# A decoder layer on one core: the sparse attention of prompt and sample tokens as one stream of items

**Profiler page.** How to read it: one execution, slowest core, us unless ns; L and a number is a source line. 1 busy time by engine, 2 the same in 40 slices (tenths; PEclk the granted TensorE clock), 3 DMA queues, 4 the chain that set the end, 5 groups by cost and what they waited for, 6 DMA issues and landing times. The chain is left out here.

```text
span 3044.8 us, 53568 instructions
## 1 busy us (share of the span) xinstructions
PE 2761.1 (91%) x22092; PEld 2495.9 (82%) x22092; DVE 1334.6 (44%) x2374; ACT 861.7 (28%) x1595; POOL 683.9 (22%) x531
## 2 busy tenths in 40 slices
PE   8999999999799869996679999778899999999996
PEld 7999999999578645553268999755799999999995
DVE  5999987031343466653133532130332423323234
ACT  4332112122233347771222221140222122120222
POOL 1222212111343200002415242000141212122223
PEclk9999999999888889995689999997799999999998
DMA  5112252322666330007835422214111111111111
GB/s 172 54 52 85 93 104 86 99 78 78 209 207 194 98 124 31 31 1 248 262 121 174 169 85 71 73 65 196 42 49 42 46 45 49 42 49 42 49 42 64
DMA packets 149205, 290.89 MB, mean 96 GB/s; under 512 B 29211, under 2 KB 93659, under 8 KB 146565
## 3 DMA queue, kind: packets, MB, share of 16 engines
q1 hardware_dynamic: 137302, 256.04, 26.2%
q0 software_dynamic: 11520, 31.47, 3.4%
q10 hardware_dynamic: 144, 0.00, 0.0%
HBM read 246.50 MB, written 51.93 MB: 98 GB/s over the span
## 5 line engine op out<-in xcount | busy, mean ns | idle before, releaser
L158 POOL TENSOR_TENSOR mlp_w_low<-mlp_w_raw,mlp_w_high 128x1024 fp32r<-128x1024 f32 x72 | 173.7, 2413 | 857.1 <-ACT mlp_w_high L154 857.1
L342 PE MATMUL in_psum<-x_high,in_w_high 128*128 128x352 f32 x1416 | 266.9, 330 | 23.9 <-DVE x_low L537 13.9
L158 POOL TENSOR_TENSOR in_w_low<-in_w_raw,in_w_high 128x1024 fp32r<-128x1024 f32 x59 | 145.1, 2460 | 574.7 <-ACT in_w_high L154 574.7
L2730 PE MATMUL mlp_psum<-mlp_in,mlp_w_high 128*128 128x352 f32 x1536 | 264.9, 324 | 0.0
L342 PEld LDWEIGHTS in_psum<-x_high,in_w_high 128*128 128x128 f32 x1416 | 236.8, 191 | 32.4 <-issue 17.1
L342 PE MATMUL in_psum<-x_low,in_w_high 128*128 128x352 f32 x1416 | 259.4, 325 | 0.0
L342 PE MATMUL in_psum<-x_high,in_w_low 128*128 128x352 f32 x1416 | 258.5, 324 | 0.0
L154 ACT ACTIVATE mlp_w_high<-mlp_w_raw 128x1024 fp32r<-128x1024 f32 x72 | 76.4, 1061 | 621.8 <-PE mlp_psum L2730 617.5
L2730 PEld LDWEIGHTS mlp_psum<-mlp_in,mlp_w_high 128*128 128x128 f32 x1536 | 251.2, 189 | 0.2
L342 PEld LDWEIGHTS in_psum<-x_low,in_w_high 128*128 128x128 f32 x1416 | 235.4, 190 | 0.0
L342 PEld LDWEIGHTS in_psum<-x_high,in_w_low 128*128 128x128 f32 x1416 | 234.2, 189 | 0.0
(11 more groups left out here) (462 smaller groups left out, 4620.2 us busy)
## 6 DMA issues: line engine op xcount, KB each, us to landing
mlp_w_raw<-in_w_mlp SPq DMA_DIRECT2D x64, 512.0 KB, 3.5
in_w_raw<-in_w_in SPq DMA_DIRECT2D x59, 512.0 KB, 4.3
ss_ring<-in_cache_slc SPq DMA_DIRECT2D x144, 128.0 KB, 4.0
u_scratch<-stage SPq DMA_DIRECT2D x32, 528.0 KB, 5.3
gdnp_page_ring<-in_cache_cmp POOLq DMA_DIRECT2D x128, 128.0 KB, 4.0
gdnp_page_ring<-in_cache_cmp SPq DMA_DIRECT2D x128, 128.0 KB, 3.8
ss_ring<-in_cache_slc POOLq DMA_DIRECT2D x112, 128.0 KB, 4.2
aux<-u_scratch SPq DMA_DIRECT2D x24, 528.0 KB, 3.8
```

The lines of the kernel that those rows point to most:

```text
L158: self.nc.gpsimd.tensor_tensor(self.low[:, i % 2, 0:k * P], self.raw[:, i % 2, 0:k * P], self.high[:, i % 2, 0:k * P].bitcast(F32), ALU.su ...
L342: return mm(psum[:, e % 2, n, 0:WN], w[:, i % 2, c * P:(c + 1) * P], a[:, c, n * WN:(n + 1) * WN], start=x == 0 and c == 0, stop=x == 2 an ...
L2730: return mm(psum[:, e % 2, n, 0:WN], w[:, i % 2, c * P:(c + 1) * P], a(c)[:, column(n)], start=x == 0 and c == 0, stop=x == 2 and c == CHU ...
```

**Old kernel.**

| what | value |
|---|---|
| median of three runs | 3046.87 us |
| the profiled execution's own time | 3046.45 us |
| its span | 3044.8 us |
| PE (TensorE matmul) busy | 2761.1 us (91%) |
| PEld (its weight loads) busy | 2495.9 us (82%) |
| DVE (VectorE) busy | 1334.6 us (44%) |
| ACT (ScalarE) busy | 861.7 us (28%) |
| POOL (GpSimd) busy | 683.9 us (22%) |
| mean granted TensorE clock | 0.933 |
| DMA | 290.89 MB, 96 GB/s on average |

**Task.**

```python
def nsa_prompt(q, kv, rel_bias, w_pos):
    ...
    kc, vc, c_end = nsa_compress(kv[:, :, 0:2], w_pos)
    ...
    o_c, o_s = lax.map(lambda xs: nsa_cmp_slc(xs[0], xs[1], kc, vc, c_end, ksb, vsb, rel_bias), (qb, pb))
    ...
    o_w = nsa_window(q.reshape(B, nqb, Q_BLOCK, NSA_KV, NSA_GQ, NSA_DH), pb, band[:, :, :, 0], band[:, :, :, 1], k_pos, rel_bias)

def nsa_sample(q, kv, rel_bias, w_pos, past_kv, win_buf):
    full = jnp.concatenate([past_kv.astype(kv.dtype), kv[:, :, :4]], axis=1)
    ...
    o_c, o_s = nsa_cmp_slc(q, q_pos, kc, vc, c_end, ksb, vsb, rel_bias)
    ...
    o_w = nsa_window(q[:, None], q_pos[None], wkv[:, None, :, 0], wkv[:, None, :, 1], k_pos[None], rel_bias)[:, 0]

    o = gt[:, :, 0] * o_c + gt[:, :, 1] * o_s + gt[:, :, 2] * o_w
```

**Change tried.** The two sparse blocks become one, `sparse`, with one list of 50 items: 32 prompt tiles and 18 sample sets (the two windows are sets now, in the same ring). The tiles of a head come in the order 0, 7, 1, 6, 2, 5, 3, 4, and sets stand after prompt items 3, 4, 6, 7, 9, 10 and so on. The set-up of both comes first. The ring has two places in place of three, and lies on the memory of two branch outputs: the convolution's is stored to device memory in the delta rule's block, the delta rule's in the new block, and the mixing block reads both back. The mixing block now takes the sparse branch first.

```diff
     done, evacuated = ring.done, ring.evacuated
-    SQ, RN = branches[:, 1, 0:2, :], branches[:, 1, 2:4, :]
+    SQ, RN = branches[:, 0, 0:2, :], branches[:, 0, 2:4, :]
     Y = branches[:, 2, :, :]
-    conv = branches[:, 0, :, :]
+    conv = branches[:, 1, :, :]
 
     with ExitStack() as ctx:
...
+            sp.dma_start(spill, conv).then_inc(sent, 16)
...
-def sparse_prompt(nc, t, u, kv, toeplitz, ident, by_token, out):
-def sparse_sample(nc, t, u, kv, pages, kct, vc, rb, ident, by_token, out):
+def sparse(nc, t, u, kv, toeplitz, ident, by_token, out, gdn, spill, space, pages, kct, vc_past, past_space, rb):
...
-    HB, SETS, SLOTS = NB // 2, 3, 3
+    HB, SETS, FIRST_SET = NB // 2, 2, 3
...
+    SLOTS, TBANKS, REGIONS, LAG = 4, 3, 4, 3
+    PROMPT, SET = range(2)
+    PAGES, NEWKEYS = "pages", "new"
+    sets = [(x, hf, c) for hf in range(2) for x, c in [(WIN, 0)] + [(SLC, c) for c in range(NCH)]]
+    NS = len(sets)
+    has_new = lambda j: sets[j][0] == WIN or sets[j][2] == NCH - 1
+    stat_of = lambda j: 2 + j
+    items = []
+    for n in range(GQ * NT):
+        items.append((PROMPT, n // NT, n % NT // 2 if n % 2 == 0 else NT - 1 - n % NT // 2))
+        items += [(SET, j, 0) for j in range(NS) if FIRST_SET + j * 3 // 2 == n]
+    NI = len(items)
+    item_of_set = {j: i for i, (kind, j, _) in enumerate(items) if kind == SET}
+    prompts_before = [sum(kind == PROMPT for kind, _, _ in items[:i]) for i in range(NI + 1)]
+    last_of_head = {r: i for i, (kind, r, _) in enumerate(items) if kind == PROMPT}
+    last_set = {hf: item_of_set[hf * (NCH + 1) + NCH] for hf in range(2)}
...
+        place = [early]
+
+        def alias(name, shape):
+            tile = nc.alloc_sbuf_tensor_at("nsa_" + name, shape, F32, offset=place[0])
+            place[0] += (4 * math.prod(shape[1:]) + 31) // 32 * 32
+            return tile
+
+        hot, rbx, const = alias("hot", [N_BUCKETS + 1, TS, NBIAS]), alias("rel_rows", [N_BUCKETS + 1, TS, P]), alias("const", [P, SC_END])
+        gtm, eqm, tmp = alias("greater", [P, IH, NBLK]), alias("equal", [P, IH, NBLK]), alias("cmp_tmp", [P, 2, TP])
+        piece = lambda a, n: const[:, a:a + n]
+        place[0] = space
+        ring = alias("ring", [P, SETS, HB, 4, 2 * PAGE])
+        place[0] = space
+        kvp = alias("kv_prompt", [P, 4, TP])
+        place[0] = past_space
+        oc_set = alias("page_out", [P, 2, NCH, P])
+
+        ps = banks(ctx, nc, "nsa_psum", 8)
+        score_bank = lambda chunk, g: ps[:, 2 * (chunk % 2) + g, :]
+        turn_bank = lambda group: ps[:, 4 + group % TBANKS, :]
...
+        def place_free(eng, j):
+            if j >= SETS:
+                eng.wait_ge(o_mm, item_of_set[j - SETS] + 1)
+            elif j == 0:
+                eng.wait_ge(v_turned, 1)
+                eng.wait_ge(cmp_ready, 1)
+            else:
+                eng.wait_ge(spilled, 16)
...
+            load(0)
+            sp.dma_start(spill, gdn).then_inc(spilled, 16)
+            load(1)
+            wanted = [(item_of_set[j - SETS] if j >= SETS else -1, 0, j) for j in range(NS)]
+            wanted += [(last_of_head[r - 2], 1, r) for r in range(2, GQ)]
+            for _, which, n in sorted(wanted):
+                if which:
+                    load(n)
+                else:
+                    load_set(sp, n, FOR_SP, set_in)
+            sp.wait_ge(spilled, 16)
...
+            for i in range(NI + LAG):
+                if i == LAG:
+                    pe.wait_ge(vc_ready, 1)
+                    pe.wait_ge(masks_ready, 1)
+                scoring = [(i, c) for c in range(n_chunks(i))] if i < NI else []
+                tailing = [(i - LAG, s) for s in range(len(groups(i - LAG)) + 1)] if i >= LAG else []
+                for which, (n, k) in merged(scoring, tailing):
+                    (tail if which else score)(n, k)
...
+            for i in range(LAG, NI + LAG):
+                copies(i - LAG, exps(i - 1) if i - 1 < NI else iter(()))
+                for hf in range(2):
+                    if i - 1 == last_set[hf]:
+                        weights(hf)
...
+            for i in range(NI + 1):
+                if i < NI:
+                    biases(i)
+                if i >= 1:
+                    scales(i - 1)
+                for hf in range(2):
+                    if i == last_set[hf]:
+                        largest(hf)
+                    if i == last_set[hf] + 2:
+                        coefficients(hf)
+                    if i == min(last_set[hf] + LAG + 2, NI):
+                        weigh(hf)
...
+            for i in range(2):
+                sp.dma_start(branches[:, 1 + i, :, :], spill[i]).then_inc(branch_in, 16)
...
+                if n >= 4:
+                    act.wait_ge(branch_in, 32)
...
+                past_space = next_place(nc)
                 kct, vc = sb(ctx, nc, "k_past", [P, NB * P]), sb(ctx, nc, "v_past", [P, NB, P])
-                delta_rule(nc, t, u, qkvs, by_token, ones, ident, norm_g[:, 0:1], branches[:, 1], o["gdn_p"], o["gdn_s"],
-                           (rows, toeplitz), pages, kct, vc)
-                sparse_prompt(nc, t, u, kv, toeplitz, ident, by_token, branches[:, 2])
-                sparse_sample(nc, t, u, kv, pages, kct, vc, rb, ident, by_token, branches[:, 2])
+                delta_rule(nc, t, u, qkvs, by_token, ones, ident, norm_g[:, 0:1], branches[:, 2], o["gdn_p"], o["gdn_s"],
+                           (rows, toeplitz), pages, kct, vc, branches[:, 1], spill[0])
+                sparse(nc, t, u, kv, toeplitz, ident, by_token, branches[:, 0], branches[:, 2], spill[1], at + 4 * 4 * W, pages, kct, vc,
+                       past_space, rb)
 
 
             x = sb(top, nc, "x", [P, CHUNKS, W], side="right")
...
-    arrays["cache_kwin"] = np.ascontiguousarray(win[:, :, 0].transpose(0, 2, 1))
-    arrays["cache_vwin"] = np.ascontiguousarray(win[:, :, 1].reshape(NB, 4, P, P).transpose(0, 2, 1, 3)).reshape(NB, P, 4 * P)
+    pages = win.reshape(NB, 4, P, 2, P)
+    arrays["cache_win_pages"] = np.concatenate([pages[:, :, :, 0].transpose(0, 1, 3, 2), pages[:, :, :, 1]], 3)
...
-    arrays["w_branch"] = np.concatenate([weight_tiles(x) for x in (a["w_pa"][0], a["w_pb"][0], w_pc)], 0)
+    arrays["w_branch"] = np.concatenate([weight_tiles(x) for x in (w_pc, a["w_pa"][0], a["w_pb"][0])], 0)
...
```

More of the change, by code:

```diff
@@ L1716, in sparse_sample @@
     NBIAS = C_FAR + 1
[L1717 to L1730 removed]
+    CMP, SLC, WIN = range(3)
@@ new lines, in chunks, with groups @@
+    def chunks(tt):
+        found = {}
+        for x, at, n in spans(tt):
+            c, part = at, 0
+            while c < at + n:
+                w = min(at + n, (c // BANK + 1) * BANK) - c
+                found.setdefault(c // BANK, []).append((x, c, w, c - at, part))
+                c, part = c + w, part + 1
+        return [found[k] for k in sorted(found)]
+    def groups(i):
+        kind, n, tt = items[i]
+        if kind == SET:
+            return [PAGES] + [NEWKEYS] * has_new(n)
+        (_, s0, _), (_, w0, _), (_, c0, nc_) = spans(tt)
+        blocks = [(SLC, s0 + b * P, b) for b in range(tt + 1)]
+        blocks += [(WIN, w0 + j * P, max(0, tt - 4) + j) for j in range(min(tt + 1, 5))]
+        return [blocks[i:i + 2] for i in range(0, len(blocks), 2)] + [[(CMP, c0, 0)]]
@@ new lines, in sparse, with merged @@
+    n_chunks = lambda i: len(chunks(items[i][2])) if items[i][0] == PROMPT else 1
+    first_chunk, first_group = [0], [0]
+    for i in range(NI):
+        first_chunk.append(first_chunk[-1] + n_chunks(i))
+        first_group.append(first_group[-1] + len(groups(i)))
+    def merged(a, b):
+        order = sorted([((k + 0.5) / len(a), 0, k) for k in range(len(a))] + [((k + 0.5) / len(b), 1, k) for k in range(len(b))])
+        return [(which, (a, b)[which][k]) for _, which, k in order]
+    with ExitStack() as ctx:
+        S = lambda nm, shape: sb(ctx, nc, "nsa_" + nm, shape)
+        kk, vtok = S("k_prompt", [P, 2, TP]), S("v_by_token", [P, 2, NT, P])
+        kc, vct, vc = S("k_cmp", [P, NC]), S("v_cmp_t", [P, NC]), S("v_cmp", [NC, P])
+        wpos = S("w_pos", [P, 2, L_CMP])
+        q, rfull, rwin = S("q_heads", [P, 2, TP]), S("bias_full", [P, 2, 2, TP]), S("bias_win", [P, 2, 2, 640])
+        early = next_place(nc)
+        s_ = S("probs", [P, SLOTS, 2, TP + 640 + NC])
+        parts = S("part_max", [P, SLOTS, 2, 3, 3])
+        mx, negm, sums, scale = (S(n, [P, SLOTS, 2, 3]) for n in ("max", "negmax", "sums", "scale"))
+        pt = S("probs_t", [P, TBANKS, 4, P])
+        bias, sc = S("sample_bias", [P, NBIAS]), S("past_scores", [P, 2, NCMP])
+        qs, kvs = S("sample_q", [P, GQ, NB * TS]), S("sample_kv", [P, 6, NB * TS])
@@ L1758, in sparse_sample @@
-        set_in = [sem(f"set_in{s}") for s in range(SETS)]
-        set_in_pool = [sem(f"set_in_pool{s}") for s in range(SETS)]
+        vn = S("v_new", [NEW, 2, 2, P])
+        parts_s, negm_s, sums_s = S("set_part_max", [P, NS + 2, 3]), S("set_negmax", [P, NS + 2]), S("set_sums", [P, NS + 2])
```

(196 more changed lines are left out.)

630 lines of the change are left out of this document (147 added, 483 removed).

**Predicted.** TensorE was taken to bound the joined stream: set-up 55 + stream 320 + page waits 25 = 400 against 474 us, then plus 13 for mixing, 61 us less: 2986 us, range 2955 to 3022.

**Outcome.** The kernel now needs 1.1% less time.

The kernel after takes 3015.68 us (median of 4 runs, 3011.9 to 3018.58) against 3049.55 us for the kernel before in the same series (4 runs): a ratio of 0.9888, 95% interval 0.987 to 0.9907. That is 33.9 us less, a little over half of the 61 us that were forecast. The profiled execution took 3014.55 us, its span is 3012.9 us, and the mean granted clock of TensorE rose from 0.933 to 0.947.

What follows compares the result with a forecast made beforehand.

Steps and rivals of the forecast that it cites:

- Direction: Whole kernel: set transfers run under prompt work, 61 us less; faster by over 0.3% at chance 0.92.
- Set-up, 55 of the 74 us: Joined set-up keeps the sample's serial ranking chain, with loads beneath it and compression added: 55 of the 74 us.
- The stream, 275 + 45 = 320 us, bound by TensorE: Joined sparse blocks: prompt 275 us plus the sample's matmuls, about 45 at full clock; VectorE and ScalarE stay below 320.
- The clock: TensorE in the stream: the sample block's 73.32 us of matmul at 0.62 become about 45 at full clock.
- path to "slower": Waits between sets idle TensorE, clock about 0.75, 299 us of matmul stretch by 100, end near 3085 us; slower 0.04.
- Page waits with a ring of two, 25 us: Stream: a set's loads take 7.6 us against a 6.4 us step; 1.5 us of waiting for each of 16 sets.
- The mixing block's reloads, plus 13 us: Mixing block: two branches, 4.3 MB, reloaded ahead of its third weight tile add 16 us, 13 after overlap.
- The extra store in the delta rule, nothing: Delta rule's block: the extra store lies beside other transfers and adds about nothing.

**Why the time fell, and by half of the forecast.**

**The main cause.** The gain is the price of the page transfers, which the joined stream (32 prompt tiles and 18 sample sets in one list) hides; the rest of the overlap gained nothing on balance. With most page loads left out (13 of 16 page sets before, 16 of 18 sets after), the kernel before took 3005.17 us and the changed kernel 3004.11 us: without transfers the two designs are level. With them, they cost the kernel before 42.1 us and the changed kernel 11.6 us. The difference, 30.5 us, is the measured 33.9 us but for 3. (The ratios behind these medians have intervals of about 8 us either way, so the match is good to some 10 us, not to 3.)

The profiled executions agree for the changed stretch alone, from the first set-up load to the mixing block's first weight load. Windows view of the kernel before, the kernel after, the kernel after without the loads of 16 sets, and the kernel before without those of 13 page sets (length, busy time and instruction count of PE, PEld, DVE, ACT and POOL, granted clock, DMA share, GB/s):

```profile
1074.26:1545.88 471.62, 364.71 (x3205) 216.05 (x3205) 236.85 (x1084) 240.99 (x691) 60.11 (x112) 0.83 0.33 111
1080.05:1514.71 434.66, 353.95 (x3205) 216.13 (x3205) 239.16 (x1084) 241.20 (x691) 61.43 (x112) 0.89 0.38 126
1074.58:1506.29 431.71, 356.52 (x3205) 217.01 (x3205) 238.70 (x1084) 241.34 (x691) 3.79 (x7) 0.88 0.14 49
1073.64:1501.15 427.51, 342.75 (x3205) 209.17 (x3205) 237.09 (x1084) 241.00 (x691) 11.31 (x21) 0.90 0.17 59
```

The transfers cost this stretch 44.1 us before and 3.0 us after. That the two are level without them is the balance of two effects: the joined set-up takes 22 us less (41.4 us against 25.4 + 38), and the stream takes 26 us more (390 us against 275 + 81 + 8 us for the prompt tiles, the sample sets and their summing up, one after the other).

Point by point:

- *Direction.* It was forecast that the set transfers run under prompt work and that the kernel gets faster. Right: TensorE waited 26.1 us for pages before and 9.5 us after.
- *Set-up, 55 of the 74 us.* Measured 51. The loads of the prompt went under the sample's ranking chain as forecast: that chain, from the first matmul of the set-up to the end of the one that spreads the flags of the chosen blocks, takes 37 us after (1084.74 to 1121.44) and 33 us before (1378.56 to 1412.03).
- *The stream, 275 + 45 = 320 us, bound by TensorE.* This step failed, and it is more than the whole miss, as every other term of the sum came out better than forecast. The stream measured 393 us, of which 9.5 are page waits. TensorE was busy for 332 us in place of the 299 us of matmul in the sum, as part of it ran at half clock, and idle for 61 us in place of 21. The forecast added the sets' matmuls to the prompt's and checked only that VectorE and ScalarE stay below in sum. But the stream goes in steps: the scores of item i, the exponentials of item i-1 and the turns and values of item i-3 belong together, and what fits the runs is that a step lasts as long as its slowest engine, though no run times the steps one by one. A set is a step of its own with 2 to 3 us of tail on TensorE, while ScalarE still has up to six exponentials of a prompt tile, of 0.30 to 0.83 us in the step that was looked at, plus 0.19 us for each sum, ahead of the next copy. Removing the 18 sets made the kernel 94.4 us faster, while their matmuls are worth 45 to 51 us (73.32 us at a clock of 0.62, and 51.49 us at 0.88 in the old kernel without its page loads). Cutting ScalarE's exponentials short, with every matmul in place, made it 33.0 us faster, though VectorE's work fell by 12 us with them. So the other engines did pace TensorE, with ScalarE busy for 60% of the stream and VectorE for 55%.
- *The clock.* The forecast took the matmuls at full clock and kept the half clock for its path to "slower". It came in part: with more and closer gaps, 59 us of the stream ran at 1.2 GHz against 9 us in the old prompt stretch and 95 of 125 us in the old sample block, and without the sets 27 us. The Trainium skill, TensorE: Matmul & The Clock Gate, section "HAM oscillation — how this bites in real kernels", describes a kernel that falls back to half clock at each wait between two short blocks of matmuls. The trace agrees in kind: the stream's half clock comes in 12 separate pieces, and each of the last eleven begins in a gap of 1.6 to 4.5 us or within 2 us of its end. On that page the waits are for transfers; here only 9.5 of the 54.2 us of gaps are.
- *Page waits with a ring of two, 25 us.* Too high: 9.5 us in 3 places by the waits view, and 3.0 us of the stretch (11.6 us by the medians of the whole kernel) by leaving the loads out. The steps were longer than the 6.4 us assumed (393 us over 50 items is 7.9), which leaves more time for each load.
- *The mixing block's reloads, plus 13 us.* Failed in size: the third weight tile came 6 us later, TensorE waited 1.8 us for it, and from the block's first load on the kernel took 1498.2 us against 1498.9 before (1497.9 to 1502.7 us in five variants with the same block). The first two tiles kept TensorE at work until then, partly at half clock.
- *The extra store in the delta rule, nothing.* The set-up's first load stood at 1080.05 us against 1074.26, but at 1071.5 to 1078.0 us in the five variants that have the same store; it cost nothing that stands out from that spread.

In sum by the same windows: set-up 23 us less, stream 15 us less with the old block's last 8 us counted, mixing the same. That is 38 us; 6 us of it are lost in the profiled execution before the set-up starts, and the spans differ by 31.9 us. That the time lies within the forecast range of 2955 to 3022 us owes something to luck: without its page waits the stream took 64 us more than the 320 forecast, and 32 us of that were made up by terms that were forecast too high (mixing block 13 us, page waits 15, set-up 4).

What was ruled out: the tile order 0, 7, 1, 6 while the sets stand in the stream (with rising tiles the kernel took 3014.09 us against 3015.68), the traffic of the transfers (without it the stream's TensorE was as busy, at the same clock of 0.92), and one misplaced copy in ScalarE's order (with the first copy of turned probabilities of a step moved ahead of the left-over exponentials, the kernel was 9.4 us slower and the gaps summed to the same). The Trainium skill, PSUM — Partial Sum Buffer, section "Engine vs sequencer instructions", says of ScalarE, VectorE and GpSimdE that their queues are strict FIFO; the trace agrees, in that the copies stand behind exponentials even while TensorE waits. What stays open is why the stream without sets is 19 us longer than the old prompt stretch, as the order of tiles was not tried without sets. The 91 us that the sets cost the stream are about 46 us of matmul at full clock, 16 us of lower clock (an estimate from 59.1 and 27.0 us at half clock) and 29 us of idle TensorE; how much of the clock's part would go with the gaps was not tried, nor was ScalarE's share told from VectorE's.

**What to carry to other kernels.**

Before two blocks are joined, ask what each is held by: what is there to be hidden is the price of the transfers (here 42 us, to be had from one run with the loads left out), and not the whole idle time beside them. In a software pipeline, add up the slowest engine of each step, and not only the busy time of each engine over the stretch: here 18 items with little work on TensorE cost 91 us where their matmuls are 45 to 51 us. When an order is changed to remove one wait, look whether the sum of all gaps fell, as a loop of several engines hands the wait on.

**What was not expected of the hardware.**

The granted clock fell among many small gaps. In the stream 35 of the 36 gaps above 0.45 us are 3.2 us or shorter and the longest is 4.5 us, yet 59 us ran at half clock in 12 pieces. Gaps of 1.6, 2.0 and 2.1 us were followed by half clock there, while one of 2.4 us (at 1485.8 us) was not. In the prompt block of before, after its first 9 us, 9 gaps of up to 2.0 us left the clock full. In the variant with the first copy moved ahead nearly the same sum of gaps, 55.3 us, came with 90 us at half clock. So the clock does not follow from the sum of the gaps, nor from the length of the last one. And the transfers themselves did not slow the matmuls: at 107 GB/s TensorE was busy for 331.76 us, at 21 GB/s for 333.77 us.
